# Gate and up products of a feed-forward layer as one 512-column and one 256-column product per weight tile

### Which function is being tuned?

```python
gate, up = jnp.split(x @ lp['w_ffn_in'], 2, axis=-1)      # 1024 -> 2 x 2816, float32
ffn = (jax.nn.silu(gate) * up) @ lp['w_ffn_out']          # 2816 -> 1024
return layer_norm(DEEPNORM_ALPHA * x + ffn, lp['ln2_g'], lp['ln2_b'])
```

### Which lines change?

The activations' rounded part and rest lie side by side, so that one matmul with w_hi multiplies 512 columns, x_hi and x_lo, into a whole bank; a second one with w_lo multiplies the 256 columns of x_hi into its first half. A block now has a bank for gate and one for up, so that A holds two blocks in place of four. ScalarE copies the second halves of both banks to SBUF, VectorE adds the first halves to them, and tanh and the two multiplications read the sum from SBUF. TensorE waits for the sum of block f - 2 before it writes block f.

```diff
--- before.py
+++ after.py
@@ -2128,8 +2128,8 @@
         w_lo = sb("ta_w_lo", [P, 2, 3, 2 * D], F32R)
         gate = sb("ta_gate", [P, OWN])
         raw_out = sb("ta_raw_out", [P, 2 * D])
-        x_hi = sb("ta_x_hi", [P, KT, OWN], F32R)
-        x_lo = sb("ta_x_lo", [P, KT, OWN], F32R)
+        x_both = sb("ta_x_both", [P, KT, 2, OWN], F32R)
+        x_hi, x_lo = x_both[:, :, 0, :], x_both[:, :, 1, :]
         h = sb("ta_h", [P, OWN_TILES, D])
         x1 = sb("ta_x1", [P, OWN_TILES, D])
         square = sb("ta_square", [P, OWN_TILES, RW])
@@ -2146,6 +2146,8 @@
 
         m_hi, m_lo, y, mix = x_hi, x_lo, h, square
         th, a = square[:, :, 0:OWN], square[:, :, OWN:2 * OWN]
+        halves = lambda f, n: A[:, 2 * (f % 2):2 * (f % 2) + 2, n * OWN:(n + 1) * OWN]
+        gu = h[:, :, :].rearrange("p q (x c) -> p q x c", c=OWN)[:, :, 0:2, :]
         aT = x1[:, 0, :].rearrange("p (k t) -> p k t", k=4)
         raw = lambda i, x: raw_out[:, :] if x == OUT else raw_in[:, raw_pair(i % 2, x), :]
         flat = lambda w: w[:, :, :, :].rearrange("p q x n -> p (q x n)")
@@ -2188,6 +2190,8 @@
         th_done = sem("ta_th_done")
         sg_done = sem("ta_sg_done")
         a_done = sem("ta_a_done")
+        part_done = sem("ta_part_done")
+        summed = sem("ta_summed")
         a_hi_done = sem("ta_a_hi_done")
         a_lo_done = sem("ta_a_lo_done")
         dn_done = sem("ta_dn_done")
@@ -2305,7 +2309,9 @@
                 def silu(f):
                     act.wait_ge(gu_done, f + 1)
                     wait(act, a_done, f - 1)
-                    nc.scalar.activation(th[:, f % 2, :], A[:, f % 4, 0:OWN], ACT.Tanh, scale=0.5).then_inc(th_done, 1)
+                    nc.scalar.activation(gu[:, f % 2, :, :], halves(f, 1), ACT.Copy).then_inc(part_done, 1)
+                    act.wait_ge(summed, f + 1)
+                    nc.scalar.activation(th[:, f % 2, :], gu[:, f % 2, GATE, :], ACT.Tanh, scale=0.5).then_inc(th_done, 1)
 
                 def round_a(f):
                     act.wait_ge(a_done, f + 1)
@@ -2424,11 +2430,14 @@
                 def silu(f):
 
                     at = th[:, f % 2, :]
+                    dve.wait_ge(part_done, f + 1)
+                    nc.vector.tensor_tensor(gu[:, f % 2, :, :], halves(f, 0), gu[:, f % 2, :, :], ALU.add).then_inc(summed, 1)
                     dve.wait_ge(th_done, f + 1)
-                    nc.vector.scalar_tensor_tensor(out=at, in0=at, scalar=1.0, in1=A[:, f % 4, 0:OWN], op0=ALU.add, op1=ALU.mult).then_inc(sg_done, 1)
+                    dve.wait_ge(summed, f + 1)
+                    nc.vector.scalar_tensor_tensor(out=at, in0=at, scalar=1.0, in1=gu[:, f % 2, GATE, :], op0=ALU.add, op1=ALU.mult).then_inc(sg_done, 1)
                     dve.wait_ge(sg_done, f + 1)
                     wait(dve, a_lo_done, f - 1)
-                    nc.vector.scalar_tensor_tensor(out=a[:, f % 2, :], in0=at, scalar=0.5, in1=A[:, f % 4, OWN:2 * OWN],
+                    nc.vector.scalar_tensor_tensor(out=a[:, f % 2, :], in0=at, scalar=0.5, in1=gu[:, f % 2, UP, :],
                                                    op0=ALU.mult, op1=ALU.mult).then_inc(a_done, 1)
                     dve.wait_ge(a_hi_done, f + 1)
                     nc.vector.tensor_tensor(a_lo[:, f % A_ROOM, :], a[:, f % 2, :], a_hi[:, f % A_ROOM, :].bitcast(F32), ALU.subtract).then_inc(a_lo_done, 1)
@@ -2516,14 +2525,14 @@
 
                 def gate_and_up(f):
                     i, q = f // 2, f % 2
-                    wait(pe, a_done, f - 3)
+                    wait(pe, summed, f - 1)
                     for x in (GATE, UP):
                         if q == 0:
                             pe.wait_ge(w_lo_done[x], i + 1)
-                        parts = [(w, m, k) for k in range(KT) for w, m in ((w_hi, x_hi), (w_lo, x_hi), (w_hi, x_lo))]
-                        for j, (w, m, k) in enumerate(parts):
-                            last = nc.tensor.matmul(A[:, f % 4, x * OWN:(x + 1) * OWN], w[:, i % 2, x, (2 * k + q) * P:(2 * k + q + 1) * P], m[:, k, :],
-                                                    start=(j == 0), stop=(j == len(parts) - 1))
+                        for k in range(KT):
+                            cols = slice((2 * k + q) * P, (2 * k + q + 1) * P)
+                            nc.tensor.matmul(A[:, 2 * (f % 2) + x, :], w_hi[:, i % 2, x, cols], x_both[:, k, :, :], start=(k == 0), stop=False)
+                            last = nc.tensor.matmul(A[:, 2 * (f % 2) + x, 0:OWN], w_lo[:, i % 2, x, cols], x_hi[:, k, :], start=False, stop=(k == KT - 1))
                     last.then_inc(gu_done, 1)
 
                 def down(f):
```

### Where does the old version spend its time?

How to read it: one execution, slowest core, us unless ns; L and a number is a source line. 1 busy time by engine, 2 the same in 40 slices (tenths; PEclk the granted TensorE clock), 3 DMA queues, 4 the chain that set the end, 5 groups by cost and what they waited for, 6 DMA issues and landing times. The chain is left out here.

```text
span 893.8 us, 20845 instructions; the slowest of 8 cores (880.4 to 893.8 us)
## 1 busy us (share of the span) xinstructions
PE 724.7 (81%) x8819; PEld 624.5 (70%) x8819; DVE 541.0 (61%) x1087; ACT 399.4 (45%) x815; POOL 227.0 (25%) x137
## 2 busy tenths in 40 slices
PE   0568898788986199989887888787477999999993
PEld 0567797788986155556666777676365999999992
DVE  5797565476656149858879799663486324333335
ACT  3564353433222187747757575443523334434510
POOL 2465421111000210111122221100102654564521
PEclk9898999899998599989878687765588999999997
DMA  7544162132310512031122220131281954654501
GB/s 215 154 134 136 48 177 82 66 95 63 99 32 27 171 51 59 3 97 41 33 73 63 62 62 15 49 106 49 75 298 32 292 179 146 227 193 142 188 1 47
DMA packets 82921, 91.22 MB, mean 102 GB/s; under 512 B 9640, under 2 KB 69483, under 8 KB 82829
## 3 DMA queue, kind: packets, MB, share of 16 engines
q1 hardware_dynamic: 82829, 89.90, 32.6%
HBM read 77.36 MB, written 12.52 MB: 101 GB/s over the span
## 5 line engine op out<-in xcount | busy, mean ns | idle before, releaser
L2263 POOL TENSOR_TENSOR ta_w_lo<-w_raw_in,ta_w_hi 128x2048 fp32r<-128x2048 f32 x20 | 94.1, 4730 | 78.0 <-ACT ta_w_hi L2303 78.0
L2525 PE MATMUL ta_A<-ta_x_hi,ta_w_hi 128*128 128x256 f32 x352 | 101.0, 287 | 1.4 <-DVE ta_x_lo L2418 1.4
L2525 PE MATMUL ta_A<-ta_x_hi,ta_w_lo 128*128 128x256 f32 x352 | 100.8, 286 | 0.0
L2525 PE MATMUL ta_A<-ta_x_lo,ta_w_hi 128*128 128x256 f32 x352 | 100.8, 286 | 0.0
L570 PE MATMUL fc_a<-h_hi,co_w_hi 128*128 128x390 f32 (+2 forms) x248 | 83.1, 335 | 3.8 <-DVE co_w_lo L407 3.0
L570 PE MATMUL fc_a<-h_hi,co_w_lo 128*128 128x390 f32 (+2 forms) x248 | 81.1, 327 | 0.0
L570 PE MATMUL fc_a<-h_lo,co_w_hi 128*128 128x390 f32 (+2 forms) x248 | 80.8, 326 | 0.0
L2525 PEld LDWEIGHTS ta_A<-ta_x_hi,ta_w_hi 128*128 128x128 f32 x352 | 68.3, 194 | 2.6 <-DVE ta_x_lo L2418 1.8
L2422 DVE TENSOR_TENSOR ta_w_lo<-ta_raw_out,ta_w_hi 128x2048 fp32r<-128x2048 f32 x11 | 26.9, 2446 | 70.9 <-ACT ta_w_hi L2303 70.9
L2525 PEld LDWEIGHTS ta_A<-ta_x_hi,ta_w_lo 128*128 128x128 f32 x352 | 68.3, 194 | 0.8
L2525 PEld LDWEIGHTS ta_A<-ta_x_lo,ta_w_hi 128*128 128x128 f32 x352 | 68.2, 194 | 0.0
(11 more groups left out here) (270 smaller groups left out, 1879.4 us busy)
## 6 DMA issues: line engine op xcount, KB each, us to landing
w_raw_in<-in_w_ffn_in SPq DMA_DIRECT2D x22, 1024.0 KB, 8.7
ta_raw_out<-in_w_ffn_out SPq DMA_DIRECT2D x11, 1024.0 KB, 5.1
co_w<-in_w_in SPq DMA_DIRECT2D x13, 512.0 KB, 5.8
sc_x<-scratch_chT SPq DMA_DIRECT2D x22, 256.0 KB
fr_x<-in_x SPq DMA_DIRECT2D x10, 512.0 KB, 4.2
w_raw_in<-in_w_out SPq DMA_DIRECT2D x4, 1024.0 KB, 5.6
sc_UV<-scratch_v SPq DMA_DIRECT2D x22, 128.0 KB, 2.9
scratch_chT<-co_sh SPq DMA_DIRECT2D x4, 576.0 KB, 3.2
```

Source lines behind the costliest of these rows:

```text
L2263: nc.gpsimd.tensor_tensor(w_lo[:, i % 2, x, :], raw(i, x), w_hi[:, i % 2, x, :].bitcast(F32), ALU.subtract).then_inc(w_lo_done[x], 1)
L2525: last = nc.tensor.matmul(A[:, f % 4, x * OWN:(x + 1) * OWN], w[:, i % 2, x, (2 * k + q) * P:(2 * k + q + 1) * P], m[:, k, :], start=(j == ...
```

### What were the times without the change?

| what | before |
|---|---|
| median of 3 runs, slowest core | 900.4 us |
| the profiled execution's own time | 895.6 us |
| its span on the core shown (core 1) | 893.8 us |
| spans of the 8 cores | 880.4 to 893.8 us |
| mean granted TensorE clock of core 1 | 0.873 |
| TensorE matmul busy, 711 to 754 us | 43.00 of 43.00 us, clock 1.00 |
| VectorE, ScalarE, GpSimd busy in that stretch | 13.24, 13.94, 24.83 us |
| gate, up and down products in the span | 688.3 to 878.3 us |

### Did it help?

Slower: a run takes 1.3% more time than it did.

The change made the kernel about 1.3% slower, where 0.4% faster had been forecast: 906.58 us in the median of 19 runs (900.96 to 941.09) against 900.4 us for the kernel before in 19 runs of its own beside them, a ratio of 1.013 (95% interval 1.010 to 1.016). In some runs of every kernel here pairs of cores (0 and 1, 2 and 3, and so on) are granted less TensorE clock and take some 20 us longer, sometimes more, and the ratio leaves the most disturbed runs out. Core by core the difference is clearer: cores whose mean granted clock was 0.88 or more had a median span of 894.3 us after (101 of them) and 884.0 us before (166, from 25 runs that stood beside the experiments).

What follows compares the result with a forecast made beforehand. The prediction took TensorE's matmuls to bound the feed-forward stage and the added work to lie beside the path. Saving 0.18 us a block, 3.9 us over 22 blocks, counted as 3.7, it forecast 896.5 us, range 887 to 906.

Steps and rivals of the forecast that it cites:

- TensorE sets the pace: Feed-forward stage: the chain of waits is TensorE's matmuls end to end, 5.76 us and 2.75 us, block after block.
- The gain of the wide products: Gate and up products: 16 wide and 16 narrow matmuls take 5.58 us a block, not 5.76; 3.7 us saved altogether.
- Copy and add at about 0.7 us each: Added work of 512 columns for each block, beside TensorE's path, priced by the 512-column subtraction at about 0.7 us each.
- Slack left for the weights' rest: GpSimd's weight subtractions before the up half: splits move back some 1.3 us; of 3.1 us of slack about 1.4 remain.
- PSUM's room for only two blocks: Gate and up results in PSUM: two blocks suffice, as a block's sum is ready some 3 us before it is needed.
- The way to the other side: Feed-forward: slack gone on some cores, or first sum late; 11 pairs at about 1.5 us, 913 us; over 2% slower 0.04.

### Why was the prediction wrong?

**Main cause of the measured outcome.** The change moved the second input of the two multiplications (gate times tanh, then times up) from PSUM to SBUF, and VectorE operations with both inputs in SBUF are held while GpSimd, which reads SBUF too, is inside an instruction. For every second block they took 1.5 and 4.7 us in place of 0.42 each. ScalarE's splits of the next weights stand behind them in its list, so a ring of ScalarE and VectorE of 18.5 us for two blocks set the pace in place of TensorE, which needs 16.8 (17.0 before). The feed-forward part took 199.8 us in place of 190.0. With the sum alone put back to PSUM the multiplications took 0.42 us again, the part took 190.3 to 191.8 us in an execution in which no core was granted less clock, and cores with undisturbed clock took 885.7 us, against 894.3 for the changed kernel and 884.0 for the one before. With GpSimd's subtraction alone cut in four it took 189.1 to 189.7 us on the six cores that were granted the full clock.

**TensorE sets the pace.** Right for the kernel before, and for every variant without the long holds. It failed for the changed one: TensorE waited 9.2 us in seven waits for weight rests that GpSimd delivered late.

**The gain of the wide products** was put at 3.7 us, by 229 ns for 512 columns and 120 for 256. The first number came from the down product. In the mixed stream a pair of a wide and a narrow product took 0.353 us, not 0.349, and a block's products 5.65 us, as these rows of the changed kernel's chain show (15 pairs left out):

```profile
712.32 0.23 PE ta_A L2534
712.56 0.12 PE ta_A L2535
...
717.97 2.77 PE ta_B L2549 x12
```

The gain is 5.76 - 5.65 = 0.11 us a block, 2.4 us over 22 blocks. The mechanism was right, the size two thirds of the forecast. (900.4 less 3.7 is 896.7; the prediction wrote 896.5.)

**Copy and add at about 0.7 us each:** right, 0.57 and 0.69 us.

**Slack left for the weights' rest, with the multiplications as long as before.** This is the step that failed: the prediction put the cost of the multiplications' new operand at nothing. It pushed the splits back by 1.3 us, for the add and tanh that now stand behind VectorE's out subtraction, and left about 1.4 of 3.1 us (3.1 less 1.3 is 1.8). That much was sound: with the sum in PSUM the subtraction of GpSimd started 1.25 us later in TensorE's period than before (778.21 against a block that starts at 779.25, then 764.70 against 764.49), and 1.8 us remained. But in the changed kernel the multiplications lasted 5.3 us longer for two blocks.

What they had to fit into was not this slack but the idle time of the ring. Once in two blocks ScalarE waits for a down product before it may overwrite the out weights. Its rows for that split, before, with the sum in PSUM, and in the changed kernel:

```profile
787.86 1.91 ACT L2303 ACTIVATE ta_w_hi<-ta_raw_out 128x2048 fp32r<-128x2048 f32 x1 [6.30 <-PE ta_B L2540]
...
772.99 1.92 ACT L2307 ACTIVATE ta_w_hi<-ta_raw_out 128x2048 fp32r<-128x2048 f32 x1 [3.57 <-PE ta_B L2549]
...
795.01 1.90 ACT L2307 ACTIVATE ta_w_hi<-ta_raw_out 128x2048 fp32r<-128x2048 f32 x1
```

Without its idle time the ring took 17.0 - 6.3 = 10.7 us before, and 16.8 - 3.6 = 13.2 us with copy and add. The holds' 5.3 us make it 18.5, which is what was measured, and more than TensorE's 16.8. Copy and add used up 2.5 us of the room, so they had their part in it. By the same sum the holds without them would give 16.0 us and might have cost nothing; that is an estimate, as no run has the holds without copy and add.

The trace of before already held the clue to the holds. VectorE's operations under a GpSimd subtraction, then that subtraction:

```profile
780.23 0.42 DVE L2428 SCALAR_TENSOR_TENSOR ta_square<-ta_square,ta_A 128x256 f32<-128x256 f32 x1 [3.45 <-ACT ta_square L2308]
780.69 0.42 DVE L2431 SCALAR_TENSOR_TENSOR ta_square<-ta_square,ta_A 128x256 f32<-128x256 f32 x1
781.59 1.52 DVE L2434 TENSOR_TENSOR ta_a_lo<-ta_square,ta_a_hi 128x256 fp32r<-128x256 f32 x1 [0.48 <-ACT ta_a_hi L2313]
```

```profile
778.21 9.38 POOL L2263 TENSOR_TENSOR ta_w_lo<-w_raw_in,ta_w_hi 128x2048 fp32r<-128x2048 f32 x2 [7.58 <-ACT ta_w_hi L2303]
```

Three operations of the same size under one GpSimd stretch: the two that read PSUM take 0.42 us, the one that reads SBUF twice 1.52. The change made the first two like the third. The Trainium skill, page "SBUF — State Buffer", section "🔬 SBUF: two separate sides", says that a VectorE operation with two SBUF inputs and a GpSimd operation that reads SBUF take turns on a shared port pair, and that whoever comes second is blocked for the whole instruction. The traces agree: the hold ended with the GpSimd instruction, fell from 4.7 to 1.4 us when that was cut in four, and spared the operations with one input in PSUM (the multiplications with the sum in PSUM took 0.42 us in all 22 blocks, the add at most 0.70).

**PSUM's room for only two blocks** was said to hold, and did, save at the start: the third block's product waited 1.1 us for the first sum, which stands behind four weight splits, the last of which had waited 5.2 us for its weights to arrive.

**The way to the other side** named late weight rests and a late first sum, at 913 us. Both happened: late rests cost 9.2 us, the late sum 1.1. But it had no cause for a delay of that size, so that it named the right place was in part luck, and it wasn't held to be the likeliest case: the time, 906.6 us, lay just above the range of 887 to 906.

The ledger of the changed kernel's feed-forward part: 190.0 us, less 2.4 for the wide products, plus 1.1 for the first sum, plus 9.2 of waits gives 197.9; measured 199.8. An estimate for the rest: the first matmul after each wait appears with 0.50 us in the chain, not 0.23, which for seven waits is 1.9 us.

The holds explain why the kernel became slower, and not why so little was gained without them. With the sum in PSUM TensorE waited 2.5 us at the third block on one core, for the whole activation of the first, and that block took 1.5 us longer at a lower clock (below): 190.0 - 2.4 + 2.5 + 1.5 = 191.6, as measured there. The late first activation ate the gain of the wide products. With GpSimd's subtraction cut in four the part took 189.1 to 189.7 us, up to 0.9 us less than before and not 2.4; on the core looked at, TensorE's weight loads still waited seven times for the rests, 2.7 us in all.

### What carries over to other kernels?

Before an operand of a VectorE operation is moved from PSUM to SBUF, look what GpSimd does at that time: if it reads SBUF in long instructions, the operation pays up to the whole length of one. Sum back into PSUM, or cut GpSimd's instruction, or leave the operation that is held off the path of whatever feeds the pace-setter. And when engines hand work to each other in a ring, add up the ring of two blocks without its idle time, here 10.7 us before, and put in every operation that will read SBUF twice beside GpSimd with the time to the end of the GpSimd instruction it can meet, here up to 4.7 us in place of 0.42, before comparing the sum with what the pace-setter needs.

### What did the runs show of the hardware?

- A 512-column fp32r matmul and a 256-column one in turn took 353 ns together, 4 ns more than their prices in streams of their like (229 and 120 ns).
- A wait of 2.5 us at the third block cost more than itself. In the kernel with the sum in PSUM, one core waited that long; its granted clock was 1.00 (2.4 GHz) from 686 to 693 us; from 693 to 696 us it was busy for 0.5 us; from 696 to 699 us the clock was 0.52, near the lower level of 1.2 GHz, and 1.00 again from 699 us on. The products of that block took some 7.1 us, from 695.9 to 703.1, and not 5.65. It isn't always so: in another execution of this kernel one core waited 2.3 us and was granted 1.00 after it, and its block took 5.8 us, while the other seven waited 2.2 to 2.4 us and their blocks took 7.3 to 7.4. What decides between the two these runs don't show.
- With the sum in PSUM, two cores of a die (0 and 1) ran from 754 to 797 us at a granted clock of 0.81, while the other two ran at 1.00 in the same execution; the stage took 208 us on core 0 and 191.6 us on core 2. Pairs with a core whose mean clock was below 0.87 were 13 of 100 in the kernel before and 61 of 200 in the changed kernel and its variants, wide or narrow. The Trainium skill, page "TensorE: Matmul & The Clock Gate", section "Seeing it yourself", names a limit that takes a whole die to 13/16 of the clock. The 0.81 agrees with the fraction; that it took one pair of cores and left the other pair of the die does not agree with the whole die. Why the variants meet it more often stays open: the counts come from several chips, and no run here isolates a cause.
